# Query and key norms: one row per head, or one 32-row tile per head, on TensorE

**Profile.** The page is one execution under the profiler, slowest core; times in us unless marked ns, Lnnn a source line. Parts: engine busy times, 40 slices in busy tenths (PEclk is TensorE's granted clock), DMA queues, the critical chain, the costliest instruction groups (busy, mean ns, idle before and its releaser), DMA issues.

```text
span 3233.4 us, 54045 instructions
## 1 busy us (share of the span) xinstructions
PE 3016.3 (93%) x21026; PEld 2785.2 (86%) x21026; DVE 2006.9 (62%) x2971; ACT 1363.3 (42%) x1825; POOL 256.2 (8%) x294
## 2 busy tenths in 40 slices
PE   5999998999666999999899999999999999999999
PEld 4799998867565898999799999999999888777887
DVE  4445886754132333653579996777774677777776
ACT  3343332354232333333334444777774444444444
POOL 1000001001000000100001111101100011111110
PEclk8999999989888999999899999999999999999999
DMA  4467878335445697977578778888888799999995
GB/s 161 162 229 273 281 270 190 119 117 196 166 166 188 264 379 259 345 272 259 183 261 293 271 279 297 302 320 318 319 321 286 279 344 339 328 325 336 336 354 189
DMA packets 227188, 854.95 MB, mean 264 GB/s; under 512 B 24768, under 2 KB 47312, under 8 KB 205104
## 3 DMA queue, kind: packets, MB, share of 16 engines
q1 hardware_dynamic: 182336, 563.68, 49.8%
q0 software_dynamic: 27088, 246.09, 21.3%
q10 hardware_dynamic: 17568, 42.48, 3.5%
HBM read 800.44 MB, written 139.26 MB: 291 GB/s over the span
## 4 chain that ended last, share of the span: by engine, by line
PE 76%; DMA 9%; DVE 8%; ACT 4%; issue 2%; DVEq 1%; SPq 0%; ACTq 0%; POOL 0%
PE ps L1547 18%; PE ps L1548 18%; PE ps L1549 18%; DMA raw<-in_v_rows 5%; PE ps L2029 4%; PE ps L2030 4%; PE ps L2031 4%; DVE w_lo L930 3%; PE ps L1994 2%; ACT w_hi L628 2%; DMA raw<-in_w_gate_oproj 2%; DMA raw<-in_w_proj 1%; PE ps L1647 1%; PE ps L1719 1%; PE ps L1582 1%
## 5 line engine op out<-in xcount | busy, mean ns | idle before, releaser
L930 DVE TENSOR_TENSOR w_lo<-raw,w_hi 128x1024 fp32r<-128x1024 f32 x864 | 1056.9, 1224 | 1020.2 <-ACT w_hi L628 1013.0
L628 ACT ACTIVATE w_hi<-raw 128x1024 fp32r<-128x1024 f32 x864 | 912.6, 1059 | 1518.6 <-PE ps L1549 900.0
L1547 PE MATMUL ps<-xs_hi,w_hi 128*128 128x320 f32 (+1 forms) x4672 | 1410.8, 302 | 47.8 <-ACT hb L670 11.8
L1548 PE MATMUL ps<-xs_lo,w_hi 128*128 128x320 f32 (+1 forms) x4672 | 1394.4, 298 | 0.0
L1549 PE MATMUL ps<-xs_hi,w_lo 128*128 128x320 f32 (+1 forms) x4672 | 1393.8, 298 | 0.0
L1547 PEld LDWEIGHTS ps<-xs_hi,w_hi 128*128 128x128 f32 x4672 | 893.7, 191 | 66.8 <-issue 43.7
L1548 PEld LDWEIGHTS ps<-xs_lo,w_hi 128*128 128x128 f32 x4672 | 894.1, 191 | 1.1
L1549 PEld LDWEIGHTS ps<-xs_hi,w_lo 128*128 128x128 f32 x4672 | 893.2, 191 | 0.0
L2029 PE MATMUL ps<-w_hi,cf_hi 128*128 128x512 f32 x1024 | 401.8, 392 | 10.8 <-DVE cf_lo L1500 10.6
L2031 PE MATMUL ps<-w_hi,cf_lo 128*128 128x512 f32 x1024 | 402.7, 393 | 0.0
L2030 PE MATMUL ps<-w_lo,cf_hi 128*128 128x512 f32 x1024 | 402.4, 393 | 0.0
(11 more groups left out here) (295 smaller groups left out, 1901.7 us busy)
## 6 DMA issues: line engine op xcount, KB each, us to landing
raw<-in_w_u SPq DMA_DIRECT2D x256, 512.0 KB, 4.7
raw<-in_v_rows SPq DMA_DIRECT2D x256, 512.0 KB, 6.4
raw<-in_w_gate_oproj SPq DMA_DIRECT2D x136, 512.0 KB, 5.6
raw<-in_w_proj SPq DMA_DIRECT2D x120, 512.0 KB, 4.6
o_sw_k<-in_sw_k POOLq DMA_DIRECT2D x32, 1020.0 KB, 7.2
o_sw_v<-in_sw_v POOLq DMA_DIRECT2D x32, 1020.0 KB, 7.1
kv<-in_k_units SPq DMA_DIRECT2D x104, 256.0 KB, 6.5
kv<-in_v_units SPq DMA_DIRECT2D x104, 256.0 KB, 7.1
```

The lines of the kernel that those rows point to most:

```text
L628: A(w_hi[:, s, :], raw[:, s, :], ACT.Copy).then_inc(hi_done, 1)
L930: TT(w_lo[:, s, :], raw[:, s, :], w_hi[:, s, :].bitcast(F32), ALU.subtract).then_inc(lo_done, 1)
L1547: pe.matmul(out, a_hi, b_hi, start=start, stop=False)
L1548: pe.matmul(out, a_hi, b_lo, start=False, stop=False)
```

**Old kernel.**

| what | before |
|---|---|
| median of 3 runs | 3236.42 us (3231.67 to 3237.03) |
| profiled execution | 3235.01 us, span 3233.4 us |
| TensorE busy | 3016.3 us (93%) |
| VectorE busy | 2006.9 us (62%) |
| ScalarE busy | 1363.3 us (42%) |
| line 1647 (sums) | 64 instructions, first and last start at 656.1 and 750.4 us |
| line 1656 (spread) | 56 instructions, first and last start at 668.0 and 758.9 us |

**Computes.**

```python
def rmsnorm(x, g):
    xf = x.astype(jnp.float32)
    y = xf * lax.rsqrt(jnp.mean(xf * xf, axis=-1, keepdims=True) + EPS)
    return (y * g.astype(jnp.float32)).astype(x.dtype)
...
    qkv = h_sw.reshape(B, T, SW_GROUPS, 3, SW_HG, SW_HD)
    q = rmsnorm(qkv[:, :, :, 0], sw_q_g[:, None, :]) * (SW_HD ** -0.5)
    k = rmsnorm(qkv[:, :, :, 1], sw_k_g[:, None, :])
...
    qm = rmsnorm(h_mq.reshape(B, T, MEM_H, MEM_HD), mem_q_g) * (MEM_HD ** -0.5)
```

**Patch.** Each head's sum of squares is formed by a weight of 32 columns of ones, at its own column tile of TensorE, so it lands on 32 partitions (32h to 32h+31) and not on one row. Root and reciprocal then run over 128 partitions (64 in the last two rounds, where two tiles are used) in place of 4 (2). The spread of head t takes 32 partitions as its contraction, at row tile 32t, with a weight whose first row is ones and whose other rows are zeros, where before it contracted over 4 rows. The counts of matmuls, columns and semaphore steps stay.

```diff
--- before.py
+++ after.py
@@ -203,9 +203,8 @@
         qk_sq = sb("qk_sq", [P, HG, NT], scope=ex)
         qk_r = sb("qk_r", [P, HG, NT], scope=ex)
 
-        r_row = sb("r_row", [HG, NT], scope=ex)
-        to_row = sb("to_row", [P, HG, HG], scope=ex)
-        from_row = sb("from_row", [HG, HG, P], scope=ex)
+        r_row = sb("r_row", [P, NT], scope=ex)
+        from_row = sb("from_row", [P, P], scope=ex)
         ex.close()
         high.close()
         high = ExitStack()
@@ -712,12 +711,12 @@
 
             def root(k):
                 act.wait_ge(sq_summed, 8 + k + 1)
+                rows_of, scale, bias = (slice(0, P), 1.0, P * EPS)
                 if k >= 2 * G:
-                    A(r_row[0:2, :], ps[0:2, 2, 0:NT], ACT.Sqrt, bias=MD * EPS).then_inc(rooted, 1)
+                    rows_of, bias = slice(0, P // 2), MD * EPS
                 elif k % 2:
-                    A(r_row[:], ps[0:HG, 2, 0:NT], ACT.Sqrt, bias=EPS, scale=1.0 / P).then_inc(rooted, 1)
-                else:
-                    A(r_row[:], ps[0:HG, 2, 0:NT], ACT.Sqrt, bias=P * EPS).then_inc(rooted, 1)
+                    scale, bias = 1.0 / P, EPS
+                A(r_row[rows_of, :], ps[rows_of, 2, 0:NT], ACT.Sqrt, bias=bias, scale=scale).then_inc(rooted, 1)
 
             squares(0)
             root(0)
@@ -1023,11 +1022,10 @@
                 split_lo(n + 5)
 
             dve.wait_ge(conv_stored, 16 * (1 + CT))
-            dve.memset(to_row[:], 0.0)
+            dve.memset(from_row[:], 0.0)
             dve.drain()
             for t in range(HG):
-                dve.memset(to_row[:, t, t:t + 1], 1.0)
-                dve.tensor_copy(from_row[:, t, :], ident[0:HG, t:t + 1].to_broadcast([HG, P]))
+                dve.memset(from_row[32 * t:32 * t + 1, :], 1.0)
 
             dve.wait_ge(ln_summed, 1)
             STT(out=cc[:], in0=strided(ps[:, 2, :], 0, [[0, CT], [1, NT]]), scalar=-1.0 / CC, in1=cc[:],
@@ -1050,7 +1048,7 @@
             last.then_inc(mk_ready, 1)
 
             def row_reciprocal(k):
-                rows = HG if k < 2 * G else 2
+                rows = P if k < 2 * G else P // 2
                 dve.wait_ge(rooted, 3 + k)
                 dve.reciprocal(r_row[0:rows, :], r_row[0:rows, :]).then_inc(row_ready, 1)
 
@@ -1643,9 +1641,11 @@
             def row_sums(k):
                 pe.wait_ge(sq_done, 8 + k + 1)
                 for t in range(HG):
-                    row = t if k < 2 * G else t // 2
-                    last = pe.matmul(ps[0:HG, 2, 0:NT], to_row[:, row, :], qk_sq[:, t, :], start=t == 0,
-                                     stop=t == HG - 1)
+                    head = t if k < 2 * G else t // 2
+                    first = k < 2 * G or t % 2 == 0
+                    final = k < 2 * G or t % 2 == 1
+                    last = pe.matmul(ps[32 * head:32 * head + 32, 2, 0:NT], ones[:, 0:32], qk_sq[:, t, :],
+                                     start=first, stop=final, tile_position=(0, 32 * head))
                 last.then_inc(sq_summed, 1)
 
             row_sums(0)
@@ -1653,7 +1653,9 @@
                 gate(2 + k)
                 pe.wait_ge(row_ready, k + 1)
                 for t in range(HG if k < 2 * G else 2):
-                    last = pe.matmul(ps[:, 3 + t, 0:NT], from_row[:, t, :], r_row[:], start=True, stop=True)
+                    part = slice(32 * t, 32 * t + 32)
+                    last = pe.matmul(ps[:, 3 + t, 0:NT], from_row[part, :], r_row[part, :], start=True, stop=True,
+                                     tile_position=(32 * t, 0))
                 last.then_inc(row_spread, 1)
                 if k < 2 * G + 1:
                     row_sums(k + 1)
```

**Effect.** Run time went down by 0.98%.

| what | before | after |
|---|---|---|
| median | 3236.18 us (3231.67 to 3237.03, 4 runs) | 3204.0 us (3197.52 to 3208.38, 4 runs) |
| ratio to before, 95% interval | | 0.9902 [0.9882, 0.9922], about 32 us |
| span of the profiled execution | 3233.4 us | 3206.8 us |
| mean granted clock of TensorE, whole kernel | 0.965 | 0.967 |

The chain of waits of the changed kernel, 679 to 701 us (start, us, what). It answers to the earlier trace rows; line 1657 is now the spread, line 1647 the sums, lines 1545 to 1547 the gate.

What follows compares the result with a forecast made beforehand. TensorE was taken to bound the eight rounds of the norms. Sums (20.6 us) and spreads (10.9 us) together save about 31 us, giving 3206 us, range 3195 to 3221.

Steps and rivals of the forecast that it cites:

- TensorE sets the pace of the rounds, and its sums and spreads lie on the chain: In the eight rounds, 656 to 760 us: row sums hold 27.6 us and spreads 16.9 us of the chain, nothing beside them.
- Column tiles overlap, so the sums fall from 27.6 to about 7 us: Sums of four heads stream at once: about 0.6 to 0.8 us a round, 1.2 us in the last two.
- Row tiles overlap alike, so the spreads fall from 16.9 to about 6 us: Spreads of four roots in the rounds, if row tiles overlap like column tiles, which no row showed: 10.9 us less.
- All of 20.6 us in the sums is the price of taking them one after another: Sums of the eight rounds: overlap on column tiles wins 20.6 us, from 27.6 to about 7 us.
- Little new wait: From a gate's end, ScalarE's work and the reciprocal take some 7.4 us with gaps, against a round of about 8.4 us.
- What follows shifts as a whole: The work after the norms hangs on their end, so it should move earlier by the whole gain, about 31 us.
- The way to the other side: Rounds: no row-tile overlap, waits at mode changes, other engines hold near 13 us; about 3236 us, or 3245; no separate chance.

**Why the prediction was right, and which step of it missed.**

The main cause is TensorE's time in the eight rounds of the norms, which set the pace there: the stretch of the norms went from 113.6 to 83.7 us. Two things make up these 29.9 us. 11.8 us come without any tile, since a kernel with serial sums and spreads as before, but with a spread that contracts over 128 rows in place of four and a weight of 128 columns for the sums, took 101.8 us there (and 0.9959 [0.9943, 0.9975] of the time before). The wide weight by itself brought 0.4 us. Most of the 11.8 us (7.5 in the sums) is TensorE's clock, which no longer falls there. The other 18.1 us (101.8 to 83.7) come with the overlap of the tiles: sums and spreads got 21.6 us shorter by it, and the gates between them, with one short wait, 3.5 us longer.

- **TensorE sets the pace of the rounds, and its sums and spreads lie on the chain.** Right. A round fell from 13.5 to 8.66 us.
- **Column tiles overlap, so the sums fall from 27.6 to about 7 us.** Right in size: 0.68 us a round, 1.21 us with only two tiles in use, and 1.29 us in the first round. That is 5 x 0.68 + 2 x 1.21 + 1.29 = 7.1 us. The 48 instructions from which the overlap was read (1.43 us, line 1719) are those of the sample values and not of the scores, which changes nothing in the estimate.
- **Row tiles overlap alike, so the spreads fall from 16.9 to about 6 us.** Right, though assumed, as no row had shown it: 0.82 + 5 x 0.75 + 2 x 0.74 = 6.05 us. The Trainium skill, "TensorEngine Tiling (Array Packing)", Key Properties, says that tiles work independently of one another. The traces agree: eight instructions took 0.75 us on row tiles and 2.15 us one after another. The same section says that a change of the tiling mode drains the engine. The runs fit that: serial sums took 2.35 us behind row tiles and 2.15 us behind whole-array matmuls.
- **All of 20.6 us in the sums is the price of taking them one after another.** This step missed. The estimate read one round of 2.25 us to show the rate, and then took the total of eight, most of which lasted 3.3 to 4.4 us, as if overlap were the only way to get it back. In these longer rounds the granted clock was 0.50 to 0.65, its lower level of 1.2 GHz for most of the time, while the round of 2.25 us ran at 1.00. Before the first of them the engine had been idle for 5.5 us; before each of the other five it had run the spread over four rows. In one of these the clock stood at 0.50 from 695.60 us on, while the spread still ran, and the sums began only at 695.92 us. With the sums' weight widened from four columns to 128 and nothing else, the stretch stayed at 113.3 us and the clock still fell in five of seven rounds. With the spread contracted over 128 rows as well it stayed at 1.00, and the changed kernel, whose spread fills four row tiles at once, holds 1.00 too:

  ```profile
  663.80:725.50 61.70, 61.70 (x442) 1.00 0.53 164
  ```

  So either half gets this part back, as each was tried without the spread over four rows: column tiles for the sums with a spread over 128 rows won 20.7 us in the stretch, row tiles for the spread with serial sums 19.6, both together 29.9 and not 40.3. The forecast came out because the total was read from the chain, and that the clock came back with it was luck: nothing in its working asked for it. A forecast made by its terms for one half alone would have fitted the sums (20.6 us) and been 9 us too low for the spread (10.9 us).
- **Little new wait.** Right in the main: 0.6 us of TensorE for the first reciprocal. One cost was not in the sum: the gate behind the first sums took 8.9 us at a mean granted clock of 0.79, beside 7.6 us at 0.95 before, as it started sooner behind the idle stretch and ran longer at the lower clock. With these two, and a second gate that was 0.5 us shorter at the upper clock, the 31.4 us that sums and spreads gave up became 29.9. In a later round the reciprocal ended at 678.91 us, 1.5 us ahead of the spread at 680.37.
- **What follows shifts as a whole.** Right up to the last stage, which began 35.0 us earlier, though 4.0 of them were there ahead of the stretch, whose start lies between 639.2 and 645.7 us in six profiles. That stage waits for transfers of weights and took between 712 and 730 us in six profiles of the same code, so a single profile can hide or add 10 us.
- **The way to the other side** (no overlap of row tiles, 9 us of waits at changes of mode, a size that no row gave, a round held near 13 us by the other engines) didn't come about. With the column tiles alone the round was 10.06 us and with both 8.66, so nothing else held it. A change of mode cost some 0.2 us in the sums above, and the gates show no new one: they took 7.23 us in the rounds at the upper clock both before and after.

Why the clock stayed up in two of the seven later rounds before is open. One of them stood behind a spread of half the length (1.27 us in place of 2.35), and the same round held its clock in the kernel with the wide weight alone. What it is in the spread over four rows that lets the clock fall is open too; 32 rows on one tile at a time were not tried.

**What to carry to other kernels.**

Where small matmuls stand between large ones on TensorE's chain, put independent ones on different row or column tiles: four float32 ones of 320 columns went from 2.15 to about 0.7 us. Before pricing them, look at the granted clock of each round and not at the sum of their time alone, as part of that time may be the clock's and can be won back in a simpler way. Here contractions over 128 rows in place of four, with a weight of mostly zeros (and a weight of 128 columns for the sums, worth 0.4 us by itself), brought 11.8 us of the stretch, where the whole change brought 29.9.

**What was not expected of the hardware.**

TensorE's clock fell while the engine was busy without a gap. In the sums from 709.20 to 713.00 us, busy 3.80 of 3.80 us, the granted clock was 0.57, behind a spread of 2.37 us that contracted over four rows. Zeros in the weight did no harm: with 128 rows, of which the weight used one, the clock held 1.00 over 93.9 us. Sums of the same eight instructions at the upper clock took 2.15 us behind a spread over 128 rows, and 2.35 us behind one over four rows (with the same 128-column weight) or behind row tiles. The gate took 7.2 us behind sums on column tiles or with the four-column weight, and 7.05 us behind serial sums with the 128-column weight.
